# Mixture-of-experts encoder trunk on one core: last two experts' rows added by one-hot products, other rows reloaded into weight-ring slots, first pointwise products taken tile by tile

**Trace summary.** One profiled execution on the slowest core, in us unless ns is written; L12 is line 12 of the kernel. 1 busy time (PEld: TensorE's weight loads), 2 busy tenths in 40 slices (PEclk: granted clock), 3 DMA queues, 4 the chain that ended last, 5 costly groups with the idle time before them and its releaser, 6 DMA issues.

```text
span 1280.6 us, 14802 instructions
## 1 busy us (share of the span) xinstructions
PE 1157.0 (90%) x5447; PEld 878.3 (69%) x5447; DVE 877.9 (69%) x1017; ACT 676.8 (53%) x860; POOL 193.4 (15%) x139
## 2 busy tenths in 40 slices
PE   6999999999899999999915999989979999999950
PEld 5789866645778888888703766445668888888840
DVE  5222154724698999889758676544488999989937
ACT  4321045610558887888635543240346887888831
POOL 3000000000202212221057000000111212222004
PEclk9999999999899999999956999999989999999985
DMA  9863330032369999999950254540537999999723
GB/s 275 254 206 132 132 132 1 1 116 99 131 233 363 377 384 385 383 387 376 350 180 34 68 157 111 158 172 34 197 134 278 373 371 389 384 384 383 290 100 129
DMA packets 66439, 289.49 MB, mean 226 GB/s; under 512 B 10748, under 2 KB 13484, under 8 KB 58019
## 3 DMA queue, kind: packets, MB, share of 16 engines
q1 hardware_dynamic: 45936, 239.22, 50.0%
q0 software_dynamic: 13824, 31.40, 7.2%
q10 hardware_dynamic: 6628, 18.20, 4.5%
HBM read 273.60 MB, written 28.02 MB: 236 GB/s over the span
## 4 chain that ended last, share of the span: by engine, by line
PE 84%; DVE 10%; ACT 2%; DMA 2%; issue 1%; ACTq 1%; SPq 0%; POOLq 0%; DVEq 0%
PE ps L635 79%; PE ps L858 2%; DVE ring_part L1603 2%; PE ps L743 2%; DVE arena L1551 1%; PE ps L879 1%; DVE x_tok L1766 1%; DVE ring_part L1744 1%; DMA arena<-in_x_dram 1%; DVE mv L1755 1%; PE ps L649 1%; DMA Y<-arena 1%; DVE x_tok L1769 1%; ACT ring L1294 0%; DVE xgT_lo L1596 0%
## 5 line engine op out<-in xcount | busy, mean ns | idle before, releaser
L1603 DVE TENSOR_TENSOR ring_part<-ring,x_hi 128x2048 fp32r<-128x2048 f32 x96 | 219.7, 2290 | 24.8 <-ACT x_hi L1049 23.7
L1603 DVE TENSOR_TENSOR ring_part<-ring,odd_hi 128x2048 fp32r<-128x2048 f32 x92 | 210.0, 2289 | 21.1 <-ACT odd_hi L1049 20.2
L1049 ACT ACTIVATE x_hi<-ring 128x2048 fp32r<-128x2048 f32 (+1 forms) x100 | 188.2, 1886 | 59.9 <-PE ps L635 56.7
L1049 ACT ACTIVATE odd_hi<-ring 128x2048 fp32r<-128x2048 f32 x92 | 176.5, 1920 | 50.2 <-PE ps L635 50.2
L635 PE MATMUL ps<-ring_part,xgT_hi 128*128 128x512 f32 x512 | 200.9, 392 | 0.0
L635 PE MATMUL ps<-x_hi,ring_part 128*128 128x512 f32 x544 | 151.9, 399 | 9.2 <-DVE ring_part L1744 6.1
L635 PEld LDWEIGHTS ps<-x_hi,ring_part 128*128 128x128 f32 x544 | 103.8, 192 | 34.5 <-issue 6.8
L635 PEld LDWEIGHTS ps<-ring_part,xgT_hi 128*128 128x128 f32 x512 | 97.4, 190 | 19.4
L635 PE MATMUL ps<-x_hi,xgT_hi 128*128 128x512 f32 x256 | 103.3, 404 | 5.6 <-DVE xgT_lo L1596 5.6
L635 PE MATMUL ps<-x_hi,xgT_lo 128*128 128x512 f32 x256 | 101.5, 396 | 0.0
L1921 POOL DMA_INDIRECT Y<-arena x32 | 32.3, 1009 | 453.2 <-ACT arena L1049 439.4
(11 more groups left out here) (219 smaller groups left out, 2062.9 us busy)
## 6 DMA issues: line engine op xcount, KB each, us to landing
ring<-in_w_gate_dram SPq DMA_DIRECT2D x32, 2048.0 KB, 11.7
ring<-in_w_up_dram SPq DMA_DIRECT2D x32, 2048.0 KB, 12.4
ring<-in_w_down_dram SPq DMA_DIRECT2D x32, 2048.0 KB, 12.6
ring<-in_w_pw_dram SPq DMA_DIRECT2D x6, 2048.0 KB, 14.2
ring<-in_w_in_attn_dram SPq DMA_DIRECT2D x5, 2048.0 KB, 10.5
arena<-Y ACTq DMA_DIRECT2D x16, 512.0 KB, 7.4
bias_rep<-bias_one ACTq DMA_DIRECT2D x1, 4608.0 KB, 17.8
arena<-arena SPq DMA_DIRECT2D x64, 66.0 KB, 2.1
```

The costliest lines, as they stand in the source:

```text
L1049: return act.activation(out_, in_, ACT.Copy)
L1603: tt(slot_part(base + p, 1)[:, 0, n], slot(base + p, 1)[:, 0, n], hi_half(p, h).bitcast(F32), ALU.subtract).then_inc(m["e_lo"], 1)
```

**Timings so far.**

- time, median of 3 runs: 1284.99 us (1282.79 to 1285.89)
- time of the profiled execution: 1282.49 us
- span of the profiled execution: 1280.6 us
- mean granted TensorE clock: 0.95 of full
- busy: TensorE / VectorE / ScalarE / GpSimd: 1157.0 (90%) / 877.9 (69%) / 676.8 (53%) / 193.4 us (15%)

**Computes.**

```python
def conv_module(x, w_pw1, b_pw1, w_dw, b_dw, g, bb, w_pw2, b_pw2):
    u = x @ w_pw1 + b_pw1                       # 512x1024 @ 1024x2048
    a, gate = jnp.split(u, 2, axis=-1)
    u = a * jax.nn.sigmoid(gate)
    u = lax.conv_general_dilated(u, w_dw[:, None, :], ...) + b_dw   # 31 taps
    u = jax.nn.silu(layer_norm(u, g, bb))
    return u @ w_pw2 + b_pw2

def moe(x, w_router, router_bias, w_gate, w_up, w_down):
    ...                                         # top 2 of 16 experts per token, gates sum to 1
    y = jnp.zeros_like(xt)
    for e in range(N_EXPERTS):
        hid = jax.nn.silu(xt @ w_gate[e]) * (xt @ w_up[e])
        y = y + gates[:, e:e + 1] * (hid @ w_down[e])
    return y.reshape(b, s, d)

for layer in range(2):
    m = attention_mixer(...) if layer == 0 else conv_module(...)
    x = layer_norm(ALPHA * x + m, ln_mix_g[layer], ln_mix_b[layer])
    f = moe(x, ...)
    x = layer_norm(ALPHA * x + f, ln_ffn_g[layer], ln_ffn_b[layer])
```

**Patch.**

1. The rows of experts 14 and 15 are no longer scattered and read back. ScalarE and VectorE write their output, scaled by the gate of each slot, as a high and a low part; one-hot matrices (token by slot) built by VectorE are multiplied with them on TensorE (32 products of 512 columns for each layer), and VectorE adds the result from PSUM to the residual. The gate of a slot comes from eight products of one column ahead of `down(14)`.
2. Y is read back after expert 13, as two loads of 2 MB into ring slots on the weights' queue, and eight VectorE instructions add it while the last experts finish. Y is filled with zeros by two DMAs early in the program.
3. The first pointwise products of block c = 0 (both halves of the gated unit) run tile by tile: 64 products of 128 columns on unsplit operands, four passes each, between the transposes of the tiles. Blocks 1 to 7 are as before; the low part of the weights of block 1 is made after the features' low parts.
4. GpSimd's scaling of the normalized rows of the first layer waits until the products of block 0 are done.
5. Small parameter loads of the convolution are issued earlier, the gates' normalization is done earlier, and the code for experts with more than 128 rows uses ring slots as its buffers.

```diff
+
+        late_y_hi = [one_pass_at("late_y_hi", arena_base + 24 * 1024, D), xgT_hi.rearrange("p k n -> p (k n)")]
+        late_y_lo = [one_pass_at("late_y_lo", arena_base + 28 * 1024, D), xgT_lo.rearrange("p k n -> p (k n)")]
+        late_tokens = [one_pass_at(f"late_tokens{n}", arena_base + kib * 1024, SEQ) for n, kib in enumerate((71, 50))]
+        late_picks = at(63, 2 * NT * P).rearrange("p (t e n) -> p t e n", t=NT, e=2)
         rsm = at(56, 16 * 256)
 
         conv_o = at(0, 4096).rearrange("p (c n) -> p c n", c=8)
...
@@ -237,21 +241,21 @@
         NDIAG = 4 * NSTEP * 32
         diag = [arena[:, first:first + NDIAG].rearrange("p (r m n) -> p r m n", r=4, m=NSTEP)
                 for first in (43 * 256, 43 * 256 + NDIAG, 37 * 256)]
-        crow4, taps4_wide = at(63, 1024), at(67, 1024)
...
@@ -288,8 +292,8 @@
 
 
         NP = 12
-        MOE = [NP + 2, NP + 2 + 48 + 8]
-        CONV = NP + 2 + 48
+        MOE = [NP + 2, NP + 2 + 50 + 8]
...
-        conv_raw, conv_lo = slot(CONV + 4), slot_part(CONV + 4)
+        conv_raw, conv_lo = conv_o, slot_part(CONV + 4)
         conv_w_hi = ring_part[:, (CONV + 5) % SLOTS, :].rearrange("p (b g k n) -> p b g k n", b=2, g=2, k=KD)
 
...
+        LATE_BANKS = [(0, 2), (6, 7), (4, 5), (1, 3)]
...
+
+            sp.wait_ge(S["preset"], 3)
+            for l in range(2):
+                sp.dma_start(Y[l].rearrange("(p r) (a n) -> p (r a) n", p=P, n=P),
+                             zeros[:, :].unsqueeze(1).broadcast_to([P, 64, P])).then_inc(S["y_zero"], 16)
...
+                for par in range(2):
+                    m.wait(sp, f"s_done{par}", 16 * 7)
+                for k in range(2):
+                    load(sp, base + 48 + k, Y[l].rearrange("(k t p) n -> k p t n", k=2, t=NT)[k], NT)
...
+                    banks = (0, 1) if e == 15 else (5, 6)
                     p = down_at(e)
                     w_lo = slot_part(base + p, KE)
                     for h in range(2):
@@ -891,9 +917,9 @@
                         for k in range(2 * h, 2 * h + 2):
                             for half in range(2):
                                 n = slice(half * 512, (half + 1) * 512)
-                                mm(ps[5 + half][:, :], hidT_hi[:, k, :], w_hi[:, k - 2 * h, n], k == 0, False)
-                                mm(ps[5 + half][:, :], hidT_hi[:, k, :], w_lo[:, k, n], False, False)
-                                ins = mm(ps[5 + half][:, :], hidT_lo[:, k, :], w_hi[:, k - 2 * h, n], False, k == KE - 1)
+                                mm(ps[banks[half]][:, :], hidT_hi[:, k, :], w_hi[:, k - 2 * h, n], k == 0, False)
+                                mm(ps[banks[half]][:, :], hidT_hi[:, k, :], w_lo[:, k, n], False, False)
+                                ins = mm(ps[banks[half]][:, :], hidT_lo[:, k, :], w_hi[:, k - 2 * h, n], False, k == KE - 1)
...
+                m.wait(pe, "picks", 4)
+                for e in range(2):
+                    for t in range(NT):
+                        ins = mm(ps[7][:, 64 + e:65 + e], late_picks[:, t, e, :], t3(late_gate, 2)[:, t, e:e + 1],
+                                 t == 0, t == NT - 1)
+                ins.then_inc(m["idx_mm"], 1)
                 down(14)
                 hidden_T(15)
                 down(15)
...
+            def late_rows(l):
+
+                m = L[l]
+
+                def part(n, t):
+                    for half, bank in enumerate(LATE_BANKS[t]):
+                        for p, y in enumerate((late_y_hi[n], late_y_lo[n])):
+                            ins = mm(ps[bank][:, :], late_tokens[n][:, t * P:(t + 1) * P], y[:, 512 * half:512 * (half + 1)],
+                                     n + p == 0, n + p == 2)
+                    if n == 1:
+                        ins.then_inc(m["y_mm"], 1)
+
+                m.wait(pe, "y_lo", 2)
+                m.wait(pe, "idx", 4)
+                part(0, 1)
+                part(0, 2)
+                m.wait(pe, "y_lo", 4)
+                for t in range(NT):
+                    if t in (0, NT - 1):
+                        part(0, t)
+                    part(1, t)
 
             def conv():
+
+                def first_halves(t):
+
+                    L[0].wait(pe, "xf2_cp", (2, 4, 5, 6)[t])
+                    if t >= 2:
+                        pe.wait_ge(S["xf2_cpV"], t - 1)
+                    cols = slice(t * P, (t + 1) * P)
+                    for gate in range(2):
+                        if t == 0:
+                            filled(pe, CONV + gate)
+                        for k in range(KD):
+                            ins = mm(ps[2 * gate][:, cols], conv_w(slot, 0, gate)[:, k, :], conv_raw[:, k, cols], k == 0, k == KD - 1)
+                        if t == NT - 1:
+                            ins.then_inc(S["pw1_mm"], 1)
+
                 for t in range(NT):
                     if t == NT - 1:
-                        keep_warm(6, 0)
+                        keep_warm(3, 5)
                     L[0].wait(pe, "ln2_z", t + 1)
                     for half in range(2):
                         if t == NT - 1 and half == 1:
@@ -972,12 +1044,15 @@
                         for k in range(4):
                             ins = pe.transpose(ps[6 + half][:, k * P:(k + 1) * P], x_tok[:, t, 4 * half + k::8], ident[:, :])
                         ins.then_inc(L[0]["xf2_mm"], 1)
+                    if t >= 1:
+                        first_halves(t - 1)
 
                 pe.wait_ge(S["cvec_in"], 16 * 9)
                 pe.transpose(ps[4][:, 0:40], vrow[0:40, :], ident[0:40, 0:40])
                 for c in range(8):
                     ins = pe.transpose(ps[5][:, c * 32:c * 32 + NTAP], crow[0:NTAP, c * P:(c + 1) * P], ident[0:NTAP, 0:NTAP])
                 ins.then_inc(S["cvec_mm"], 1)
+                first_halves(NT - 1)
                 pe.wait_ge(S["xf0_lo"], 2 * NT + NT)
 
...
@@ -1013,7 +1088,8 @@
                     return mm(ps[4][:, :], ones[:, :], conv_o[:, c, :], c == 0, c == 7)
 
                 for c in range(8):
-                    gated_halves(c)
+                    if c >= 1:
+                        gated_halves(c)
                     if c >= 2:
                         side_taps(c - 2)
...
@@ -1210,6 +1288,14 @@
                     for half in range(2):
                         copy(y_sb[:, e % 2, 512 * half:512 * (half + 1)], ps[5 + half][:, :]).then_inc(m["y_cp"], 1)
 
+                def late_high(n):
+                    m.wait(act, "w_mm", 2 * down_at(14 + n) + 2)
+                    if n == 0:
+                        m.wait(act, "idx", 4)
+                    for half in range(2):
...
@@ -1220,8 +1306,10 @@
                     for h in range(2):
                         weight_high(gate_at(e + 1), h, i)
                     rows_high(e + 1, i)
-                    for h in range(2):
-                        weight_high(up_at(e + 1), h, i)
+                    weight_high(up_at(e + 1), 0, i)
+                    if e == 14:
+                        rows_out(13)
+                    weight_high(up_at(e + 1), 1, i)
                     hidden_high(e, i)
 
...
-                rows_out(15)
+                late_high(0)
+                late_high(1)
 
             def more_tiles(l):
                 m = L[l]
...
                 m = L[l]
-                m.wait(act, "y_all", 1)
-                for t in range(NT):
-                    for k in range(2):
-                        act.dma_start(yload[t][:, k, :], Y[l][k * SEQ + t * P:k * SEQ + (t + 1) * P, :])\
-                           .then_inc(m[f"y_in{t}"], 16)
-
                 if l == 0:
                     m.wait(act, "w_mm", 96)
                     for c in range(4):
                         filled(act, CONV + c)
-                    for c in range(2):
-                        conv_weight_high(c)
+                    m.wait(act, "y_add", 8)
+                    conv_weight_high(1)
                 load_table(ACT.Sqrt)
...
-            def rest_of_routing(l):
-                m = L[l]
-
+            def chosen_scores():
                 link(tt(mtmp, m0, scores_s, ALU.mult))
                 link(dve.reduce_sum(g01[:, 0:4], t3(mtmp, NE), X_AXIS))
                 link(tt(mtmp, m1, scores_s, ALU.mult))
                 link(dve.reduce_sum(g01[:, 4:8], t3(mtmp, NE), X_AXIS))
+
+            def rest_of_routing(l):
+                m = L[l]
+
                 link(tt(gden, g01[:, 0:4], g01[:, 4:8], ALU.add))
                 link(dve.reciprocal(gden, gden))
                 link(tt(g01.rearrange("p (k t) -> p k t", k=2), g01.rearrange("p (k t) -> p k t", k=2),
...
@@ -1585,6 +1671,52 @@
                 link(tt(tmp, tmp, f4[:, :, 1], ALU.add))
                 link(dve.tensor_copy(rows_in, tmp))
                 tt(rows_out, tmp, f4[:, :, 2], ALU.add).then_inc(m[done], 1)
+
+            def late_gates(l):
+
+                shape = [P, NT, 2, P]
+                tt(late_picks, mats[:, 1, :].unsqueeze(1).unsqueeze(1).broadcast_to(shape),
```

(128 more changed lines are left out.)

62 lines of the change are left out of this document (38 added, 24 removed).

**Predicted.** TensorE was taken to bound experts and convolution, VectorE with the norm the stretch between. First layer 22 us saved, second layer 5, less 4 of costs: 23 us, 1285 to 1262 us, range 1252 to 1273.

**Outcome.** Run time went down by 0.58%.

| | before | after |
|---|---|---|
| time, median of 7 runs | 1282.79 us (1281.03 to 1289.61) | 1277.36 us (1272.95 to 1282.40) |
| ratio to before | 1 | 0.9942, 95% interval 0.9919 to 0.9965 |
| profiled execution: time / span | 1282.49 / 1280.6 us | 1272.95 / 1271.1 us |
| granted TensorE clock, mean | 0.95 | 0.97 |

Faster by 0.58% by the ratio of the rounds (0.42% by the two medians), not by the 1.8% that was forecast.

A forecast was written before the change was run, and what follows sets the result against it.

The forecast's parts named there:

- TensorE is nearly idle between the experts and the convolution: First layer, 642.3 to 698.75 us: TensorE stands nearly idle, and VectorE with the norm sets that stretch.
- 22 us less were forecast: First layer's sum: 5 + 10 + 12 - 2 - 3 = 22 us saved.
- The norm starts about 10 us behind the last expert's product: First layer: only the row split and some four additions stand ahead of the norm, instead of 15 us; saves 5.
- The four tiles take 15 us instead of 26: First layer's norm: half additions from PSUM replace those from memory, GpSimd's scaling no longer beside them; saves 10 us.
- The long run of products starts at about 686 us: First layer's convolution: the run then starts with block 1 instead of block 0.
- The 12 us of block 0: First layer's convolution: block 0 cost 12 of the run's 119.65 us and no longer starts it; saves 12.
- 2 us of low parts: First layer, start of the long run: block 1 adds 2 us for its weights' low part.
- 3 us of products between the tiles: First layer: 64 products of 128 columns cost 14 us, most fits between the tiles, some 3 us do not.
- The rest of that run stays as it was: First layer's products behind block 0: the sum holds no term for GpSimd's scaling there.
- The second layer's end gains 5 us: Second layer's norm: starts about when it did, one addition less for each tile; saves 5 us.
- Gate products and masks cost 4 us: Experts, both layers: eight gate products and 3 us of early VectorE masks cost some 2 us each layer, 4 together.
- The zero fills of Y as the way to a slower kernel: Fills of 8 MB hold back attention bias loads or expert weights by 30 us: 1292 us; slower given 0.03.

**Why the prediction missed: direction right, the gain forecast three times too large.**

The change made the kernel 0.58% faster (ratio 0.9942, interval 0.9919 to 0.9965). The main cause of so small a gain: GpSimd's scaling of the first layer's normalized rows, 31 us of work that used to run beside the norm, was moved behind the products of block 0, and there it ran beside VectorE's taps. A tap took 2.8 us instead of 0.7, the low parts of the next weights came late, and TensorE, which had run without a gap from here on, stood for 9.18 us and then for 1.57; the products behind the longer gap also began at the low clock (0.63 us each instead of 0.39). With that scaling left out of the computation the kernel took 1264.5 us, 0.9827 of the kernel before, and the stretch from the last expert's product to the products behind the channel sums (sums over all channels for the convolution's layer norm) lasted 164.5 us instead of 177.3. The second cause: the two new reloads of Y take two places in the ring of six slots ahead of the four convolution weight loads, so the fourth of these gets the slot that only the last expert's product frees, and ScalarE waited for all four before it touched the norm. With ScalarE waiting for the two that it needs, the ratio was 0.9896 and the stretch 169.6 us. With both edits: 1258.4 us, 0.9790, 156.7 us; the two add up.

Point by point:

- That TensorE is nearly idle between the experts and the convolution, and that the norm sets that stretch: right. What was built on it was not: from the last expert's product to the products behind the channel sums it took 177.3 us instead of 183.25, where 22 us less were forecast.
- The norm starts about 10 us behind the last expert's product, 5 us sooner than before: right, 10.5 us against 15.1.
- The four tiles take 15 us instead of 26, as the additions from memory are gone and GpSimd no longer stretches what is left: a miss. They took 22 us (655.82 to 677.99), with VectorE idle for 7.03 us. The prediction counted instructions and never asked what else ScalarE waits for. The last weight load was issued when the last expert's product freed its slot, at 645.3 us, and landed at 663.05, 17.7 us behind that product; before the change it was issued at 629.0 us, and none of the loads there took longer than 15.5 us, so ScalarE found its weights there when it began to split them 9.4 us behind the product. The second layer, where no such wait exists, shows what the instructions alone give: 14.8 us, where 23.0 stood.
- The long run of products starts at about 686 us, 44 us behind the last expert's product: measured 50 us behind it, at 695.7 us; with ScalarE freed from the two loads, 43 us.
- The 12 us of block 0 leave the run of products, and 2 us of low parts and 3 us of products between the tiles stand against them: the 12 are right, the 5 did not show. With the products of block 0 behind the norm again, as 48 of 512 columns, and all else as changed, the kernel took 1290.8 us, 1.0041 of the kernel before: 1.0% or about 13 us more than with the products tile by tile, where the forecast's terms make 7. The run of products started equally late in both (50.8 and 50.4 us behind the last expert's product), with 12.79 us of block 0 ahead in one of them. Part of the way there was not foreseen: by the chains of the two profiled executions, in which VectorE is held by GpSimd, it was the earlier start of the taps, 57 us behind that product instead of 64, that carried the gain on. So the size is right, and luck has a share in it. The 64 four-pass products cost what had been worked out: the 16 of a tile took 3.7 to 3.8 us at the full clock, 0.23 us each, and 5.3 us for the first tile, where the granted clock was 0.78.
- The rest of that run stays as it was: the step that failed most. The prediction saw that GpSimd leaves the norm, even priced its stretch there (an addition of 1.28 us taking 3.45), took the relief as gain, and did not put the same 31 us down where the diff sends them, beside taps and low parts that VectorE must finish for TensorE to go on. From the first product of block 1 to the products behind the channel sums it took about 127 us, where it had taken about 114, and 114 again with the scaling left out: 13 us.
- The second layer's end gains 5 us: right in direction, 6.2 measured (45.2 to 39.0 us). The moments (mean and variance of the rows) end 25.0 us behind the last expert's product instead of 34.1, and 8.2 of these 9.1 us come from the tiles. Of the gain 1.9 us are given back up to the end of VectorE's last two instructions, of which the second now runs beside GpSimd's last (2.06 and 3.25 us instead of 2.18 and 1.23), and 0.9 us behind them.
- Gate products and masks cost 4 us, 2 in each layer: right in size for the first. From the product group that starts at 423.02 us in the kernel before, the first layer's experts took 219.3 us to their last product; from the same group it took 221.1 to 221.3 in the changed kernel and in six edits of it: 2.0 more, and the eight gate products are a row of 1.84. The masks stand ahead of that and cannot be told from the scatter there. In the second layer the cost is hidden behind the granted clock near the routing (1.00 over the 20 us from 917 us, where the kernel before had 0.88 over those from 920).
- The zero fills of Y as the way to a slower kernel: they cost nothing that shows. The fills stand in the queue at 110.9 us, and the first attention row of the chain comes at 171.66 us instead of 171.28, which is the 0.38 us that the profiled execution was already behind at 87 us.

The sum: forecast 22 + 5 - 4 = 23 us. The first layer's stretch held 13 us of new stall and 7 us of held norm against it, and gave 5.9; with the scaling left out and two loads waited for it gave 26.6 (183.25 to 156.7), more than the 22 that were forecast for it, which held the scaling's cost in the norm to be gone and put none in its new place.

How the two engines hold each other shows in the rows. Beside GpSimd's `tensor_tensor` each tap, which reads two operands from SBUF, takes the length of one GpSimd instruction (2.8 us for 2.70 to 2.85; GpSimd's take 2.35 alone), as if each waited for a whole one of the other's. In the norm of the second layer GpSimd is at work at the same time, and the additions that read one operand from PSUM are not stretched at all:

```profile
1248.45 2.35 POOL L2155 TENSOR_TENSOR x_tok<-x_tok,arena 128x1024 f32<-128x1024 f32 x1 [40.12 <-ACT x_tok L1393]
```

```profile
1248.54 1.28 DVE L1913 TENSOR_TENSOR x_tok<-ps,x_tok 128x512 f32<-128x512 f32 x2
```

The Trainium skill, page "SBUF — State Buffer", section "Who interferes with whom", states that a VectorE instruction with two SBUF inputs contends with a GpSimd instruction that reads SBUF, that the pair of ports the two engines share is an exclusive lock, and that a VectorE instruction with at most one SBUF input outside the two-port modes does not contend. This trace agrees on both sides: 2.8 against 0.7 us for the taps, 1.28 us for two half additions from PSUM beside GpSimd.

So the change moved the scaling away from a stage that it had itself made a better place for it: with the additions reading PSUM, GpSimd disturbs the norm less. With the scaling back beside the norm the kernel took 1273.5 us, 0.9890 of the kernel before. With the scaling held until the products of block 5 were done it took 1272.9 us, 0.9918, and seven taps took 19.61 us there instead of 4.72.

What stays open: the seven runs of the changed kernel spread over 9.5 us. The profiled one has the highest granted clock of them (0.969, shared by one run at 1275.7 us; the others 0.960 to 0.965); the slower ones have no profile. The profiled executions of the changed kernel and of six edits of it, all with the same code up to there, show where such a spread lies: the last expert's product ended at 645.31 to 652.85 us, and all of these 7.5 us were there already at the product group that starts at 424.03 us in the fastest and 431.55 in the slowest, 3.8 of them at an attention weight load that was issued at 87.24 and 91.05 us. From 370 to 400 us the granted clock was 0.96 in that fastest execution and 0.89 in the slowest. Why it differs from one execution to the next stays open.

**What to carry to other kernels.**

Work that is moved off one stage's chain lands beside another stage's: look up which engine is nearly full there (VectorE was busy for 25.6 of 30 us in the taps before the change) and whether the two disturb each other, before counting the relief as gain. Reloads that take places in a ring of weight slots push a later weight load behind a later product, and every engine that waits for that load with it; so wait only for the loads that the next instruction reads. Where GpSimd must run beside VectorE, the better place is where VectorE's long instructions read PSUM, not where they read two operands from SBUF.

**What the runs showed of the hardware.**

- The stretch does not depend on the place: seven taps took 4.72 us alone, 19.56 us beside GpSimd at 722 us (products of block 0 behind the norm again) and 19.61 us at 776 us (scaling held until block 5 was done).
- It depends on the instructions that meet. In the same two runs the low parts of the weights, which also read two operands from SBUF, began beside a `tensor_scalar` of GpSimd and took 2.35 us as alone; beside its `tensor_tensor` they took 6.66 in the whole change. And a VectorE `tensor_scalar`, which reads one tensor, was stretched from 0.48 us in the kernel before to 2.62 beside GpSimd's `tensor_tensor`. What decides in each case was not tested. The two rows, before and after:

```profile
713.95 0.48 DVE L1830 TENSOR_SCALAR arena<-arena 128x512 f32<-128x512 f32 x1
```

```profile
704.51 2.62 DVE L1979 TENSOR_SCALAR arena<-arena 128x512 f32<-128x512 f32 x1
```

- Even an instruction of 128x1 pays it: a `scalar_tensor_tensor` on the moments, 0.16 us alone, took 1.68 us in the second layer's norm with GpSimd at work:

```profile
1253.87 1.68 DVE L1905 SCALAR_TENSOR_TENSOR mv<-mv 128x1 f32<-128x1 f32 x1
```

- The late one-hot products behind a gap of 3 us can run at the low clock: with ScalarE waiting for two weight loads instead of four TensorE stood for 3.07 us, and the next products took 0.63 us each where they had taken 0.39, the granted clock from 650 to 660 us being 0.74:

```profile
655.56 0.80 PE L660 MATMUL ps<-late_y_hi,late_tokens 128*128 128x512 f32 x1 [3.07 <-DVE xgT_lo L1721]
656.16 0.63 PE L660 MATMUL ps<-late_y_lo,late_tokens 128*128 128x512 f32 x1
```

  In the whole change's profiled execution the same gap of 3.1 us was followed by products at the full clock (granted clock 1.00 from 645 to 655 us); the gap alone does not decide it.
